# Beginning two chunks of the out projection inside the last head's chain of an fp32 encoder layer

## What was changed

Before the last head's transposes, TensorE takes the blocks of the first six heads of chunk 0 (12 of 16); the two of the seventh head come after the transposed probabilities; 6 blocks of chunk 1 come after the last head's product, 8 more after its transposed output. When the last head's output is copied, the two remaining blocks of each chunk follow. The spreading of the gate and the product for the router's bias move behind chunks 1 and 2. Each chunk gets a bank from a table, and the gate's spread other banks. The two halves of a chunk share one accumulation in which only the first matmul clears the bank.

```diff
+        OUT_BANK = (B_Q, B_K, B_AT, B_O, B_S, B_S + 1, B_AT, B_O)
+        GATE1_BANK = (B_V, B_S, B_S + 1, B_MOD)
...
+            def out_part(ch, k0, k1):
+                n = QKV_CH + ch
+                for a in range(TT):
+                    for k in range(k0, k1):
+                        last = mm(psum[:, OUT_BANK[ch], VD * a:VD * (a + 1)], attn_t[:, k, P * a:P * (a + 1)],
+                                  slot16(n % RING)[:, k, :], start=k == 0 and a == 0, stop=k == KT - 1,
+                                  skip_group_check=True)
+                if k1 == KT:
+                    last.then_inc(w_used, 1)
+
+            def out_loaded(ch):
+                n = QKV_CH + ch
+                pe.wait_ge(w_loaded[n % RING], 16 * (n // RING + 1))
...
+            done_k = 2 * (HEADS - 1)
+            pe.wait_ge(ot_copied, done_k - 2)
+            out_loaded(0)
+            out_part(0, 0, done_k - 2)
             transpose_probs(last_head)
+            out_part(0, done_k - 2, done_k)
             attend(last_head, 1)
+            out_loaded(1)
+            out_part(1, 0, 6)
             transpose_out(last_head)
-
+            out_part(1, 6, done_k)
             pe.wait_ge(ot_copied, 2 * HEADS)
+            out_part(0, done_k, KT)
+            out_part(1, done_k, KT)
...
-            for ch in range(OUT_CH):
-                n = QKV_CH + ch
-                pe.wait_ge(w_loaded[n % RING], 16 * (n // RING + 1))
-                if ch >= 4:
+            pe.wait_ge(diag_ready, 1)
+            pe.wait_ge(qkv_ready, QKV_CH)
+            sum_mod(23, 1)
+            for i, b in enumerate(GATE1_BANK):
+                if b == B_MOD:
+                    pe.wait_ge(mod_ready, 24)
+                spread_diag(i, b)
+            for ch in range(2, OUT_CH):
+                out_loaded(ch)
+                if ch >= 6:
                     pe.wait_ge(y_read, ch - 3)
-                for a in range(TT):
-                    for k in range(KT):
-                        last = mm(psum[:, 3 + ch % 4, VD * a:VD * (a + 1)], attn_t[:, k, P * a:P * (a + 1)],
-                                  slot16(n % RING)[:, k, :], start=k == 0, stop=k == KT - 1)
-                last.then_inc(w_used, 1)
-                if ch == 0:
-                    pe.wait_ge(diag_ready, 1)
-                    pe.wait_ge(qkv_ready, QKV_CH)
-                    sum_mod(23, 1)
-                    for i, b in enumerate((B_Q, B_K, B_V, B_MOD)):
-                        if b == B_MOD:
-                            pe.wait_ge(mod_ready, 24)
-                        spread_diag(i, b)
-                if ch == 1:
+                out_part(ch, 0, KT)
+                if ch == 2:
                     pe.wait_ge(gate_ready, 4)
                     pe.wait_ge(router_loaded, 64)
...
                     last.then_inc(bias_spread, 1)
-                if ch >= 1:
-                    transpose_x1(ch - 1)
-                if ch >= 2:
-                    add_logits(ch - 2)
+                    transpose_x1(0)
+                transpose_x1(ch - 1)
+                add_logits(ch - 2)
```

More of the change, by code:

```diff
@@ L829, in _ @@
             copy_out(HEADS - 1)
-            for n, b in enumerate((B_Q, B_K, B_V, B_MOD)):
+            for n, b in enumerate(GATE1_BANK):
                 keep_gate1(n, b)
@@ L1069, in _ @@
                     dve.wait_ge(x1_ready, ch)
-                v.tensor_tensor(y_tmp, psum[:, 3 + ch % 4, :].rearrange("p (a n) -> p a n", a=TT),
+                v.tensor_tensor(y_tmp, psum[:, OUT_BANK[ch], :].rearrange("p (a n) -> p a n", a=TT),
                                 gate1[:, cols].unsqueeze(1).to_broadcast([P, TT, VD]), ALU.mult).then_inc(y_read, 1)
```

## What the kernel has to compute

```python
def diff_attention(h, w_in, w_out, ...):
    q, k, v = jnp.split(h @ w_in, 3, axis=-1)          # 8 heads; q, k: 2 x 128, v: 256
    ...
        p = jax.nn.softmax(s - slopes * dist, axis=-1)
        a = p[:, :, 0] - lam * p[:, :, 1]
        return jnp.einsum('bhqk,bhkv->bhqv', a, v_t)
    o = rms_norm(o, subln_g) * (1.0 - lam_init)         # per head
    return o.reshape(bsz, t, DA_WIDTH) @ w_out          # the out projection, 2048 x 2048

def reference(x, c, ada_w, ...):
    sh1, sc1, g1, sh2, sc2, g2 = split(silu(c) @ ada_w + ada_b, 6)
    x = x + g1 * diff_attention(rms_norm(x, norm1_g) * (1 + sc1) + sh1, ...)
    hf = rms_norm(x, norm2_g) * (1 + sc2) + sh2
    x = x + g2 * hierarchical_moe(hf, ...)              # router, then SwiGLU experts
    return rms_norm(x, final_g)
```

## The kernel as it stood

| | |
|---|---|
| time, median of 3 runs | 1600.62 us (1599.5 to 1601.64) |
| the profiled execution: span | 1598.7 us (its own time is not listed beside the three runs) |
| TensorE (matmul) busy | 1164.8 us, 73% |
| VectorE busy | 626.6 us, 39% |
| ScalarE busy | 149.6 us, 9% |
| mean granted TensorE clock | 0.881 |
| HBM traffic | 575.02 MB read, 361 GB/s over the span |

### Profiler output for the unedited kernel

How to read it: one execution, slowest core, us unless ns; L and a number is a source line. 1 busy time by engine, 2 the same in 40 slices (tenths; PEclk the granted TensorE clock), 3 DMA queues, 4 the chain that set the end, 5 groups by cost and what they waited for, 6 DMA issues and landing times.

```text
span 1598.7 us, 20914 instructions
## 1 busy us (share of the span) xinstructions
PE 1164.8 (73%) x8438; PEld 757.4 (47%) x8438; DVE 626.6 (39%) x1109; ACT 149.6 (9%) x354; POOL 111.3 (7%) x143
## 2 busy tenths in 40 slices
PE   2298899999998998867657558657557557657655
PEld 1286788888886887424224224224113223223211
DVE  6476766666874012454214114214213213213213
ACT  3000411212222011100000000000000000000001
POOL 4232111111111000100000000000000000000000
PEclk9598999999997998988879888779878888788877
DMA  9997999999994644899999999999999999999995
GB/s 315 348 349 258 348 371 365 368 313 304 375 375 159 229 158 158 342 414 407 412 414 413 413 414 414 413 414 415 413 413 416 412 413 415 413 413 415 414 412 227
DMA packets 183544, 577.75 MB, mean 361 GB/s; under 512 B 10278, under 2 KB 75980, under 8 KB 166604
## 3 DMA queue, kind: packets, MB, share of 16 engines
q1 hardware_dynamic: 156604, 474.37, 76.5%
q0 software_dynamic: 26896, 102.77, 17.9%
HBM read 575.02 MB, written 2.10 MB: 361 GB/s over the span
## 4 chain that ended last, share of the span: by engine, by line
PE 47%; DMA 36%; SPq 7%; DVE 6%; another core or an unknown queue 1%; issue 1%; ACT 1%; DVEq 0%; POOL 0%; ACTq 0%; POOLq 0%
DMA ring<-in_moe_w_gu_dram 25%; PE psum L492 10%; PE psum L607 7%; PE psum L673 7%; SPq L318 6%; DMA ring<-in_moe_w_d_dram 6%; PE psum L502 5%; PE psum L649 4%; DMA ring<-in_da_w_in_dram 4%; PE psum L722 4%; PE psum L702 3%; DVE arena L938 2%; PE psum L533 2%; SPq L321 1%
## 5 line engine op out<-in xcount | busy, mean ns | idle before, releaser
L673 PE MATMUL psum<-ring,ada_ring 128*32 128x256 f32 x4000 | 305.2, 460 | 197.0 <-DMA ring<-in_moe_w_gu_dram 196.8
L673 PEld LDWEIGHTS psum<-ring,ada_ring 128*32 128x32 f32 x4000 | 139.2, 128 | 360.0 <-DMA ring<-in_moe_w_gu_dram 254.8
L938 DVE SCALAR_TENSOR_TENSOR arena<-ada_ring,silu_c,arena 128x512 f32<-128x512 f32 x360 | 270.6, 752 | 28.2 <-DMA ada_ring<-in_ada_w_dram 16.6
L702 PE MATMUL psum<-ring,arena 128*32 128x512 f32 x1024 | 161.0, 770 | 34.3 <-DMA ring<-in_moe_w_d_dram 22.3
L492 PE MATMUL psum<-region_b,ring 128*128 128x256 f32 x768 | 167.8, 379 | 0.0
L1234 DVE TENSOR_SCALAR arena<-arena 128x128 f32<-128x128 f32 x32 | 7.2, 227 | 389.0 <-ACT arena L862 389.0
L492 PEld LDWEIGHTS psum<-region_b,ring 128*128 128x128 f32 x768 | 145.0, 190 | 19.2
L1245 DVE TENSOR_TENSOR arena<-psum,arena 32x512 f32<-32x512 f32 x112 | 76.9, 687 | 186.1 <-PE psum L702 183.4
L375 POOL DMA_DIRECT2D ada_ring<-in_ada_w_dram x128 | 98.0, 768 | 368.3 <-DVE arena L938 361.0
L607 PE MATMUL psum<-ring,region_a 128*128 128x256 f32 x512 | 115.3, 387 | 0.9 <-ACT region_a L790 0.9
L607 PEld LDWEIGHTS psum<-ring,region_a 128*128 128x128 f32 x512 | 98.9, 194 | 15.5 <-ACT region_a L790 1.3
(11 more groups left out here) (197 smaller groups left out, 713.2 us busy)
## 6 DMA issues: line engine op xcount, KB each, us to landing
ring<-in_moe_w_gu_dram SPq DMA_DIRECT2D x125, 2048.0 KB, 25.1
ring<-in_moe_w_d_dram SPq DMA_DIRECT2D x64, 2048.0 KB, 23.4
ada_ring<-in_ada_w_dram POOLq DMA_DIRECT2D x64, 1024.0 KB, 9.8
ring<-in_da_w_in_dram SPq DMA_DIRECT2D x24, 2048.0 KB, 27.8
ada_ring<-in_ada_w_dram POOLq DMA_DIRECT2D x64, 512.0 KB, 9.7
ring<-in_da_w_out_dram SPq DMA_DIRECT2D x8, 2048.0 KB, 24.9
region_a<-in_x_dram SPq DMA_DIRECT2D x1, 2048.0 KB, 12.1
region_b<-in_x_dram POOLq DMA_DIRECT2D x1, 2048.0 KB, 7.8
```

The costliest lines, as they stand in the source:

```text
L673: last = mm(psum[32 * n:32 * n + 32, B_GU, 0:256].rearrange("p (a b) -> p a b", a=2), x_items[:, k, SLOTS * i:SLOTS * (i + 1)], w[:, kk, : ...
L702: last = mm(psum[32 * n:32 * n + 32, B_D + i % 2, :], hid_t[:, k, :], w[:, kk, n, :], start=k == 0, stop=k == FT - 1)
L938: ins = v.scalar_tensor_tensor(out=acc[:, par, :], in0=w, scalar=silu_c[:, k:k + 1], in1=acc[:, par, :], op0=ALU.mult, op1=ALU.add)
```

## Timing with the edit

The edit saved 0.92% of the run time.

| | before | after |
|---|---|---|
| time, median of 4 runs each | 1600.06 us (1598.47 to 1601.64) | 1585.11 us (1583.79 to 1590.72) |
| ratio after to before | | 0.9908, 95% interval 0.9887 to 0.993 |
| span of the profiled execution | 1598.7 us | 1583.4 us (its own time 1585.09) |
| mean granted TensorE clock | 0.881 | 0.891 |

The change is faster by 15.0 us by the medians; the interval allows 11 to 18 us. The forecast was 1585.5 us.

A forecast was written before the change was run, and what follows sets the result against it. Bound: TensorE and the chain it waits for, not transfers. Idle 9.6, slow product 1.8 and slow chunk 3.1 give 14.5 us; 1600.6 - 14.5 - 0.6 = 1585.5 us, 8 times in 10 between 1581 and 1591.

The forecast's parts named there:

- 1.8 + 3.1 us in the forecast's sum: Lower clock in the last head's product (3.78 against 1.97 us) and chunk 0 (17.04 against 13.98), expected back.
- hold the chain up by some 5 us: Last head's chain: 24 chunk matmuls last 10.5 us against a 4.82 us gap; later waits have enough other work.
- the 1580.5 us that a costly delay would have meant: Short-first-block run's rival: the late chain holds back gate, loads and chunks behind, so shortening gives 1580.5 us; no chance given.
- The end moves with TensorE: Expert stage: its loads begin earlier by what TensorE gains, and the end moves with them, to 1585.5 us.
- The strongest doubt: Expert stage: transfers begin no earlier, through the delayed gate or a byte limit; 1600 us; within 0.2%: 0.05.
- the slots that the chunks free: Expert stage: loads wait for slots freed by the chunks, so they should begin earlier by what TensorE gains.
- The smaller waits and slow transposes, put at 0.6 us: TensorE around the change: smaller waits may add one us; the sum to 1585.5 us subtracts 0.6 for them.
- 1589 to 1592 was expected: Only-chunk-0 run: reopened 3.2 and 0.9 us of idle give 1589.2 us, up to 1592 if the clock falls.

The follow-up runs named there:

- the short first block: The changed kernel with 12 instead of 24 matmuls of chunk 0 before the transposed probabilities, 4 behind them, 12 before the transposed output; 1588.70 us, ratio 0.9918.

## Review

### Why the prediction was right

The prediction gave 1585.5 us; the median is 1585.11, 15.0 us faster (ratio 0.9908, 95% interval 0.9887 to 0.993). The main cause of the gain is that TensorE no longer stands idle in the chain of the last attention head (softmax, transposes, product, norm, copies): 10.3 us of waits are filled with work of the out projection that had to be done anyway, and the clock that those waits cost comes back.

- *The gain is the interleaving.* With the new banks and the new order kept, but both chunks whole behind the last head, the kernel took 1600.17 us, as before (ratio 0.9999, 0.9989 to 1.0008). Shown.
- *Part of it is the clock* (1.8 + 3.1 us in the forecast's sum). With 21 useless matmuls in the waits of the kernel before, the product took 1.99 us instead of 3.78 and the first chunk 14.08 instead of 17.04, and the time fell by 3.7 us (interval 2.2 to 5.1). Less than 4.9 arrives when the clock alone is given back, as the norm behind the product then waits 1.06 us for VectorE. In the kernel before, TensorE had stood idle for 4.82 us and done one pair of transposes when the clock fell from its higher level, 2.4 GHz, to 1.2 GHz (1.00 from 481.6 to 482.0 us, 0.50 from 482.7 us on). The Trainium skill, "TensorE: Matmul & The Clock Gate", section "HAM oscillation — how this bites in real kernels", says that a long wait between bursts of matmuls brings the half clock back and the next burst starts slow; by that rule, filling the gaps keeps the higher level, and the trace agrees: the granted clock was 0.80 from 465 to 493 us before and 1.00 after.
- *24 matmuls before the transposes take 10.5 us, more than twice the gap, hold the chain up by some 5 us, and the late chain costs nothing.* The block took 10.53 us and the last head's transposes ended 4.2 us later against the start of the stretch (11.4 us behind it instead of 7.2). TensorE found work at every wait of the chain: its first idle time stands behind both chunks, 0.25 us at 529.30. Cutting the block to 12 matmuls gave 1588.70 us, not the 1580.5 us that a costly delay would have meant, and 1586.36 us with the router's bias product moved elsewhere; holding the chain up less showed no gain.
- *The end moves with TensorE.* The strongest doubt was that the expert stage's loads would not start earlier, since the late chain holds up the gate or since transfers are the limit there already. They did start earlier: the queue issued them 16.2 us earlier, at a time when the transfers had room (share 0.36 from 638 to 648 us before and 0.18 from 620 to 630 us after, against 1.02 in the expert stage). Over eight kernels (before, after and six variants) the gain in time lay within 1.4 us of the gain in TensorE's stretch, which runs from just before the last head's chain to the fifth chunk. The gate does not decide: it released the loads behind it at 510.93 instead of 514.55 us, only 3.6 earlier, and with both chunks put back whole behind the last head it released them only at 530.54 us, 16.0 us later than in the kernel before, and the time was that of the kernel before, 1600.17 us.
- *The path to the end is longer than the forecast said.* It had the loads wait for the slots that the chunks free. Those loads did come earlier, but the chain of work that ended last goes on behind the chunks through the router and the first experts, and the load that is waited for gets its slot from an expert's matmuls, at 665.87 us instead of 683.79. The gain passes through that path all the same.
- *Sizes.* Two terms were a little off and cancelled, so that the hit to 0.4 us is in part luck. The smaller waits and slow transposes, put at 0.6 us, were 1.7 us (0.68 + 0.50 + 0.52); TensorE gained 16.0 us by the sum and 16.4 as measured. Of that 15.4 reached the end in the trace: early in the expert stage four loads needed 17.87 us to be issued instead of 15.34. That the queue was full because the transfers had become the limit is argued from the rate of 412 GB/s behind it; no run took it apart.

What the runs did not settle: with only chunk 0 spread the time was 1595.70 us where 1589 to 1592 was expected. Its trace accounts for it: 4.1 us of idle, 3.1 us of clock lost at once, and 3.3 us of a second fall of the clock some 40 us later, behind a row of narrow matmuls and without idling. With the router's bias product moved out of that row the fall stood behind the product's new place and was shorter, and the time was 1592.68 us. What decides whether such a row lets the clock fall stays open: the changed kernel has the same row, and its one profiled execution shows no fall. That its other executions, from 1583.79 to 1590.72 us, have none is not shown.

### What to carry to other kernels

Where TensorE waits in a chain that has no successor to overlap with, begin the next product with the part of its contraction whose inputs are done, and leave the open sum in its own bank; count the wait and the clock lost behind it, here 10.3 and some 6 us (product 1.9, first chunk 3.1, transposes 1.0). The part put in front of the chain may be longer than the gap, as long as TensorE has work for every later wait and nothing downstream waits for the chain sooner. Whether the end moves is decided by what the last stage waits for: here its loads wait for slots that TensorE frees, so nearly all of the gain arrived, 15.0 of 16.4 us.

### What was not expected of the hardware

- The clock also fell while TensorE was busy without a gap by the profile's count, behind rows of narrow matmuls (36 and 128 columns): the granted clock was 0.51 over 7 us with only chunk 0 spread and 0.51 over 5.5 us with the short first block, at 7.00 of 7.00 and 5.50 of 5.50 us busy, and cost about 3 us each time. In the profiled execution of the changed kernel the same row ran at 1.00.
- The stretch before the change is not steady: the transposed output of head 6 began between 475.68 and 478.69 us in seven of the eight profiled executions, and at 469.12 us in one, whose whole time was 1576.81 us. Differences of 1 or 2 us between single executions here say nothing, so the stretch was measured from a start of its own.
